# A two-layer hybrid decoder trunk: new orders of work on four engines, a split of the first loads, and a later place for the last attention unit's weighted values

## The diff under test

On TensorE, `att_values(c, 3)` moves from ahead of the projection `Z_` to behind it, ahead of `Z_ + 1`. On VectorE, `out_att(c, 2)` moves ahead of `keys(n, 1)` and `out_hgrn(c, 1)`. On ScalarE, `decay` and `exp_prev(c, 2)` move forward, ahead of `exp_cur(c, 1)` and `exp_bk(n, 1)`; `state_bf(c, 1)` moves behind `copy_v(n, 0)`. On GpSimd, `head_norm(c, 1)` goes ahead of both `queries`, and the first weight loads are issued at other places of step 0. The constants are split over two semaphores, the first (identity and `g_pre`) enough for the first tile's transposes; the load of `g_post` and the first load of the residual move into step 0.

```diff
@@ -162,6 +162,7 @@
         pcb, pmsb = pc.bitcast(BF16), pms.bitcast(BF16)
 
 
+        s_const0 = sem("const0")
         s_const = sem("const")
         s_gpost = sem("gpost")
 
@@ -243,7 +244,7 @@
         s_yn = sem("yn")
         s_yx = sem("yx")
 
-        n_const = 9
+        n_const0, n_const = 2, 7
         N_RECAST = len(GROUPS) + 4
 
         def steps():
@@ -284,15 +285,14 @@
                     sp.dma_start(out=Wout[:, h], in_=w1_out[:, h]).then_inc(s_wo[1][h], 16)
 
                 load_x(0)
-                for t_, c_ in ((ident, c_ident), (tribf, c_tribf), (mprev, c_mprev), (mcur, c_mcur), (m0, c_m0),
-                               (gpre, g_pre_t), (lbt, lb_t)):
+                for t_, c_ in ((ident, c_ident), (gpre, g_pre_t)):
+                    sp.dma_start(out=t_[:], in_=c_).then_inc(s_const0, 16)
+                for t_, c_ in ((m0, c_m0), (lbt, lb_t), (tribf, c_tribf), (mprev, c_mprev), (mcur, c_mcur)):
                     sp.dma_start(out=t_[:], in_=c_).then_inc(s_const, 16)
                 sp.dma_start(out=ghead[:].rearrange("p l v -> p (l v)"), in_=g_head.rearrange("(o l) v -> o (l v)", o=1).partition_broadcast(128)).then_inc(s_const, 16)
                 sp.dma_start(out=esink[:].rearrange("p l v -> p (l v)"), in_=sinks.rearrange("(o l) v -> o (l v)", o=1).partition_broadcast(128)).then_inc(s_const, 16)
-                sp.dma_start(out=gpost[:], in_=g_post[0:1, :].partition_broadcast(128)).then_inc(s_gpost, 16)
                 load_cs(0)
                 load_cs(1)
-                load_xr(0)
                 load_x(1)
                 for n, c, d in steps():
                     edge = n == NT - 1
@@ -328,6 +328,9 @@
                         load_group(V_ + 1, s_PV, 2 * NT)
                     if d == NT - 1:
                         load_wout(1)
+                    if n == 0:
+                        sp.dma_start(out=gpost[:], in_=g_post[0:1, :].partition_broadcast(128)).then_inc(s_gpost, 16)
+                        load_xr(0)
                     if c is not None:
                         sp.wait_ge(s_Oa, 4 * (c + 1))
                         sp.dma_start_transpose(out=OT[:, 8:16, :], in_=O_bf[:, 1024:2048]).then_inc(s_OT[1], 16)
@@ -449,7 +452,7 @@
                     if part == 1:
                         ins.then_inc(s_Y, 1)
 
-                pe.wait_ge(s_const, 16 * n_const)
+                pe.wait_ge(s_const0, 16 * n_const0)
                 X(0)
                 for n, c, d in steps():
                     if n is None:
@@ -460,6 +463,8 @@
                         proj_T(n, F_, P0, s_F)
                         after(pe, s_zs, 4 * n - 2)
                         proj_T(n, F_ + 1, P1, s_F)
+                    if c == 0:
+                        pe.wait_ge(s_const, 16 * n_const)
                     if c is not None:
                         pe.wait_ge(s_kk, 2 * (c + 1))
                         pe.wait_ge(s_qq, 2 * c + 1)
@@ -538,11 +543,12 @@
                             X(n + 1)
                         pe.wait_ge(s_u, 2 * n + 1)
                         proj(n, V_ + 1, P1, s_PV)
-                    if c is not None:
-                        att_values(c, 3)
                     if n is not None:
                         pe.wait_ge(s_V, 2 * n + 1)
                         proj(n, Z_, P0, s_PZ)
+                    if c is not None:
+                        att_values(c, 3)
+                    if n is not None:
                         pe.wait_ge(s_V, 2 * n + 2)
                         proj(n, Z_ + 1, P1, s_PZ)
                         if d is not None:
@@ -651,11 +657,11 @@
                         act.wait_ge(s_q2, 3 * (g + 1))
                         act.activation(out=tR[:, (i - 2) * 512:(i - 1) * 512], in_=(P2, P3)[i - 2], func=AF.Tanh, scale=0.5).then_inc(s_tZ, 1)
 
+                square_x(0)
                 act.wait_ge(s_const, 16 * n_const)
                 act.activation(out=esink[:], in_=esink[:], func=AF.Exp).then_inc(s_lbe, 1)
                 act.wait_ge(s_lb, 1)
                 act.activation(out=C1[:], in_=C1[:], func=AF.Exp).then_inc(s_lbe, 1)
-                square_x(0)
                 for n, c, d in steps():
                     if n is not None:
                         tanh_f(n, 0)
@@ -675,14 +681,14 @@
                         copy_va(n)
                         tanh_q(n, 0)
                     if c is not None:
+                        if not last(c):
+                            decay(c)
                         exp_cur(c, 1)
+                        exp_prev(c, 2)
                     if n is not None:
                         exp_bk(n, 1)
                         exp_bq(n, 1)
                     if c is not None:
-                        if not last(c):
-                            decay(c)
-                        exp_prev(c, 2)
                         square_o(c, 1)
                     if n is not None:
                         if n + 1 < G:
@@ -693,13 +699,14 @@
                         if not last(c):
                             state_bf(c, 0)
                         exp_prev(c, 3)
-                        if not last(c):
-                            state_bf(c, 1)
                         exp_cur(c, 3)
                     if d is not None:
                         square_y(d)
                     if n is not None:
                         copy_v(n, 0)
+                    if c is not None and not last(c):
+                        state_bf(c, 1)
+                    if n is not None:
                         copy_v(n, 1)
                         for i in range(4):
                             tanh_z(n, i)
@@ -862,6 +869,9 @@
                         after(dve, s_Oa, 4 * g)
                         dve.scalar_tensor_tensor(out=gate_a[:, hs], in0=tR[:, hs], scalar=1.0, in1=(P2, P3)[i - 2], op0=ALU.add, op1=ALU.mult).then_inc(s_zs, 1)
 
+                norm_x(0)
+                dve.wait_ge(s_const0, 16 * n_const0)
+                copy_xT(0)
                 dve.wait_ge(s_const, 16 * n_const)
 
                 dve.tensor_tensor(out=C1[:], in0=lbt[:, 1, :], in1=lbt[:, 0, :], op=ALU.subtract).then_inc(s_lb, 1)
@@ -871,8 +881,6 @@
                 dve.wait_ge(s_lb, 3)
                 dve.reciprocal(out=C1[:], in_=C1[:]).then_inc(s_lb, 1)
                 dve.wait_ge(s_lb, 4)
-                norm_x(0)
-                copy_xT(0)
                 for n, c, d in steps():
                     if n is not None:
                         key_gate(n, 0)
@@ -915,11 +923,12 @@
                         silu_q(n, 1)
                         if n + 1 < G:
                             norm_x(n + 1)
+                    if c is not None:
+                        out_att(c, 2)
                     if n is not None:
                         keys(n, 1)
                     if c is not None:
                         out_hgrn(c, 1)
-                        out_att(c, 2)
                     if n is not None and n + 1 < G:
                         copy_xT(n + 1)
                     if d is not None:
@@ -1018,9 +1027,8 @@
                 pool.memset(nhalf[:], -0.5).then_inc(s_set, 1)
                 pool.wait_ge(s_set, 1)
                 rstd(0, ssx, rx, D, s_sqx, s_rxa, s_rx, s_xn)
-                for j in (QA_ + 1, KV_, Q_, Q_ + 1):
+                for j in (QA_ + 1, KV_, Q_):
                     load_group(j)
-                pool.wait_ge(s_const, 16 * n_const)
                 FIRST_RECAST = 4
                 qav = qa[:].rearrange("p (j g t c) -> p j g t c", j=8, g=2, t=2)
                 kav = ka[:].rearrange("p (a r) -> p a r", a=2)[:, :, 0:64].rearrange("p a (t c) -> p a t c", t=2)
@@ -1028,40 +1036,42 @@
                     if n is not None:
                         rotate(n, 0, qav[:, :, 0], 8)
                     if n == 0:
+                        load_group(Q_ + 1)
+                    if n is not None:
+                        rotate(n, 1, qav[:, :, 1], 8)
+                    if n == 0:
                         load_group(V_)
-                    if n is not None:
-                        rotate(n, 1, qav[:, :, 1], 8)
                     if c is not None:
                         head_norm(c, 0)
+                    if n is not None:
+                        rotate(n, 2, kav, 2)
                     if n == 0:
                         load_group(V_ + 1)
-                    if n is not None:
-                        rotate(n, 2, kav, 2)
-                    if n == 0:
                         load_group(Z_)
                     if c is not None and not last(c):
                         state_decay(c, 0)
                         state_decay(c, 1)
                     if n is not None and n + 1 < G:
                         rstd(n + 1, ssx, rx, D, s_sqx, s_rxa, s_rx, s_xn)
+                    if c is not None:
+                        head_norm(c, 1)
+                    if n is not None:
+                        queries(n, 0)
+                        queries(n, 1)
                     if n == 0:
```

(30 more changed lines are left out.)

## The computation

```python
# x (16, 2048, 1024) float32, DEPTH = 2 layers
def hybrid_layer(x, w_in, w_out, g_pre, g_post, lb, g_head, sinks):
    h = rms_norm(x, g_pre)
    proj = jnp.einsum('bsd,de->bse', h, w_in)                  # 1024 -> 6400
    q_h, f_h, i_h, z_h, q_a, k_a, v_a, z_a = jnp.split(proj, SPLIT_POINTS, axis=-1)
    o_h = hgrn2(q_h, f_h, i_h, lb)       # chunkwise gated recurrence, 8 heads of 128, state 128x128
    o_h = rms_norm(o_h, g_head).reshape(B, S, HG_WIDTH).astype(z_h.dtype) * jax.nn.silu(z_h)
    pos = jnp.arange(S)
    q_a = rotary(q_a.reshape(B, S, 16, 64), pos)
    k_a = rotary(k_a.reshape(B, S, 2, 64), pos)
    v_a = v_a.reshape(B, S, 2, 64)
    o_a = sliding_window_attention(q_a, k_a, v_a, sinks).astype(z_a.dtype) * jax.nn.silu(z_a)
    y = jnp.einsum('bse,ed->bsd', jnp.concatenate([o_h, o_a], axis=-1), w_out)   # 2048 -> 1024
    return x + rms_norm(y, g_post)
```

## Baseline

| | before |
|---|---|
| median of 3 runs | 2802.95 us (2696.11 to 2827.99) |
| profiled execution, own time | 2695.71 us |
| its span, slowest core | 2694.2 us (all cores 2683.3 to 2694.2) |
| TensorE busy in matmuls | 2432.9 us, 90% |
| VectorE busy | 1815.9 us, 67% |
| ScalarE busy | 1331.1 us, 49% |
| GpSimd busy | 1327.6 us, 49% |
| mean granted TensorE clock | 0.956 |

### Its profile

The page is one execution under the profiler, slowest core; times in us unless marked ns, Lnnn a source line. Parts: engine busy times, 40 slices in busy tenths (PEclk is TensorE's granted clock), DMA queues, the critical chain, the costliest instruction groups (busy, mean ns, idle before and its releaser), DMA issues.

```text
span 2694.2 us, 68313 instructions; the slowest of 8 cores (2683.3 to 2694.2 us)
## 1 busy us (share of the span) xinstructions
PE 2432.9 (90%) x20832; PEld 1435.1 (53%) x20832; DVE 1815.9 (67%) x4664; ACT 1331.1 (49%) x2279; POOL 1327.6 (49%) x1498
## 2 busy tenths in 40 slices
PE   3489999999999999999998999999999999999996
PEld 2255555555555555555555555555555555555553
DVE  1177676676677667667667767767767777776774
ACT  1145455455455455445455555545545545544542
POOL 2154555554555555454545455445455545545543
PEclk8699999999999999999999999999999999999998
DMA  9932644635554532332574232232233234133122
GB/s 162 143 64 57 111 87 79 113 80 93 105 96 82 113 82 46 79 77 47 127 229 132 63 82 63 62 82 63 61 79 75 50 82 82 46 78 83 50 67 60
DMA packets 360835, 231.01 MB, mean 86 GB/s; under 512 B 298400, under 2 KB 333728, under 8 KB 358688
## 3 DMA queue, kind: packets, MB, share of 16 engines
q1 hardware_dynamic: 325152, 192.05, 30.3%
q0 software_dynamic: 35328, 34.61, 9.7%
HBM read 157.38 MB, written 50.86 MB: 77 GB/s over the span
## 4 chain that ended last, share of the span: by engine, by line
PE 32%; DVE 23%; issue 22%; POOL 13%; ACT 6%; DVEq 1%; DMA 1%; ACTq 1%; POOLq 1%; SPq 0%
PE P L369 20%; PE P L360 9%; DVE lf L744 6%; POOL S L997 5%; DVE O_bf L802 4%; POOL rq L969 3%; POOL qqT L975 3%; DVE S L789 3%; DVE O_bf L847 2%; DVE tR L830 2%; DVE Mm L737 1%; ACT EK L587 1%; DVE tR L831 1%; POOL rq L967 1%; ACT L577 1%
## 5 line engine op out<-in xcount | busy, mean ns | idle before, releaser
L369 PE MATMUL P<-Win,xT 128*128 128x512 bf16 (+1 forms) x4608 | 1094.3, 391 | 31.6 <-DMA Win<-w_in 29.0
L369 PEld LDWEIGHTS P<-Win,xT 128*128 128x128 bf16 x4608 | 448.1, 103 | 519.9 <-issue 152.9
L360 PE MATMUL P<-xT,Win 128*128 128x128 bf16 x8192 | 496.0, 221 | 10.8 <-DMA Win<-w_in 9.2
L360 PEld LDWEIGHTS P<-xT,Win 128*128 128x128 bf16 x8192 | 477.8, 99 | 41.0 <-issue 12.3
L448 PE MATMUL P<-Wout,OT 128*128 128x512 bf16 x2048 | 485.6, 380 | 3.2 <-DVE tY L854 2.0
L986 POOL TENSOR_TENSOR qa<-tR 128x256 bf16<-128x256 f32 x128 | 94.0, 734 | 542.9 <-DVE tR L828 542.9
L448 PEld LDWEIGHTS P<-Wout,OT 128*128 128x128 bf16 x2048 | 191.8, 98 | 218.0 <-issue 7.8
L847 DVE SCALAR_TENSOR_TENSOR O_bf<-pms,rden,gate_a 128x64 bf16<-128x64 f32 x1024 | 220.1, 276 | 65.5 <-DVE rden L841 65.3
L649 ACT ACTIVATE tT<-P 128x512 f32<-128x512 f32 x128 | 76.4, 597 | 379.8 <-PE P L369 379.8
L997 POOL TENSOR_TENSOR S<-S,ab 128x512 f32<-128x512 f32 x120 | 124.5, 1037 | 274.9 <-ACT ab L597 274.9
L1004 POOL TENSOR_TENSOR xr<-xr,tY 128x1024 f32<-128x1024 f32 x64 | 150.3, 2348 | 202.0 <-DVE tY L854 202.0
(11 more groups left out here) (95 smaller groups left out, 4040.3 us busy)
## 6 DMA issues: line engine op xcount, KB each, us to landing
xt<-x SPq DMA_DIRECT2D x64, 512.0 KB, 4.1
xr<-x SPq DMA_DIRECT2D x64, 512.0 KB, 3.8
x<-xr SPq DMA_DIRECT2D x32, 512.0 KB, 3.4
out<-xr SPq DMA_DIRECT2D x32, 512.0 KB, 3.0
Win<-w_in POOLq DMA_DIRECT2D x12, 1024.0 KB, 21.2
w_in<-w_in POOLq DMA_DIRECT2D x12, 1024.0 KB, 12.7
Win<-w_in SPq DMA_DIRECT2D x12, 1024.0 KB, 10.9
Wout<-w_out POOLq DMA_DIRECT2D x2, 2048.0 KB, 18.7
```

The source lines that it names most:

```text
L360: ins = pe.matmul(bank[:, hh * 128:(hh + 1) * 128], lhsT=Wg[j][:, c, hh * 128:(hh + 1) * 128], rhs=xT[:, c, :], start=(c == 0), stop=(c == 7))
L369: ins = pe.matmul(bank[:, 0:w], lhsT=xT[:, c, :], rhs=Wg[j][:, c, :], start=(c == 0), stop=(c == 7))
```

## Measured

The kernel now needs 8.5% less time.

| | before | after |
|---|---|---|
| median, 4 runs each | 2749.53 us (2695.68 to 2827.99) | 2467.01 us (2465.25 to 2468.96) |
| ratio | | 0.9151, 95% interval 0.9129 to 0.9173 |
| span of the profiled execution, slowest core | 2694.2 us | 2463.7 us |
| TensorE busy | 2432.9 us | 2339.3 us |
| TensorE idle (span less busy) | 261.3 us | 124.4 us |

The kernel is 8.5% faster.

A forecast was written before the change was run, and what follows sets the result against it. TensorE was taken to bound the kernel, its matmuls filling 90% of the span. 116.7 + 94 + 9.8, about 220 us off 2694.2, gave near 2475; 15 us left for small waits made 2490 us, between 2455 and 2600.

The forecast's parts named there:

- the wait lies on TensorE's path and comes back whole: Ahead of the last attention unit's weighted values: TensorE's waits of about 2.05 us in 57 of 64 steps, 116.7 us, go.
- the wait costs more than its length: Behind each such TensorE wait: granted clock 0.50 for 3.3 us, costing 1.65 us more each time.
- why VectorE was late: In the step shown: norm_x waits 1.46 us for GpSimd, which stood 4.52 us for the decay factor; out_att(2) ends at 2001.8.
- the change attacks the wait three times: At TensorE's wait: out_att(2) follows norm_x, ending near 1999.1; the decay comes earlier; one projection in front buffers 1.7 us.
- The start: At the start: TensorE's 9.8 us wait for queries behind GpSimd's weight issues goes, as the loads move behind them.
- The earlier constants give little: At the first tile: the weights still pace it, so loading constants earlier brings little; no size given.
- the loss to the clock: Behind the waits for the shared bank: 1.65 us lost at half clock over 57 steps, 94 us.
- the 15 us kept for small waits in place of the old one: On TensorE: 15 us left for new waits, above all fourth gate projections for norm_y and Z_ + 1 for values' second copy.
- The chain through GpSimd, VectorE and ScalarE: Rival: this chain sets the step, the 2 us reappear elsewhere; about 2700 us, up to 2760; slower by over 2%: 0.02.

## Afterwards

### Why the prediction was right, and which terms were off

The main cause of the 8.5% is this. In the kernel before, TensorE stood about 2 us idle in 57 of 64 steps ahead of the last attention unit's weighted values, because VectorE read the unit before too late out of the PSUM bank that the units share, and in the middle of the run the granted clock fell to 0.50 behind 45 of 55 of these gaps. The change takes the gap away (116.7 us of this wait became 11.6), and with it the falls (154 us at 0.50 in the middle of the run became none).

The prediction said that the wait lies on TensorE's path and comes back whole. That holds: the kernel is bound by TensorE, and idle time on it fell by 136.9 us, from 261.3 to 124.4 of the profiled span; 111 of the 136.9 are waits for that bank.

It said that the wait costs more than its length, since the clock behind it is 0.50. With nine matmuls that compute nothing put into the gap, so that only its idleness went, the kernel took 2630.07 us (ratio 0.9732, interval 0.9688 to 0.9777) and ran at 1.00 in the middle. The Trainium skill, "TensorE: Matmul & The Clock Gate", section "Part 1: The HAM clock gate", says that the throttled clock is the default and that activity lifts it; by that rule a filled gap can keep the clock up, and the run agrees.

The size of this term was off. The prediction took the loss of 1.65 us behind all 57 waits, 94 us; the record of the clock shows 45 stretches in the middle, 154 us, half of which is 77 us. One step was read and taken for all: steps of 38.9 us, without the fall, stood among those of 40.6.

It read why VectorE was late: norm_x waits for GpSimd, and GpSimd for the state's decay factor from ScalarE. That was right, and it is most of the story. It left out that norm_x, the scaling of the next tile by VectorE, was itself long: 1.68 us as the median before and 0.75 after, 0.9 us of the lateness. It ran beside GpSimd's product for the queries before and ahead of it after; whether that is the reason no run shows. With that one exponential moved earlier in the kernel before, and nothing else, the time was 2506.04 us (ratio 0.9296). In the changed kernel with only the moves on TensorE and VectorE put back, it was 2476.43 us (ratio 0.9164).

It said that the change attacks the wait three times, and gave the three no prices. They don't add. VectorE's earlier read alone gave 2516.06 us, TensorE's later place alone 2539.12, the decay factor alone 2506.04, each from 2696: savings of 180, 157 and 190 us. The whole change, which has the 14 us of the start and three smaller moves besides, saves 229. Any one of the three takes the 2 us gap away or below half a microsecond in most steps, and then the falls of the clock go too; the next finds little left.

The start was put at 9.8 us, for the queries that stood behind GpSimd's weight issues. With the changes of the start alone the kernel took 2681.43 us, 14.3 less. The earlier constants give little, as it said: the first projection starts at 18.55 us instead of 30.34, but the second tile's at 111.35 instead of 110.70, as the weights pace the first tile. TensorE's waits for weights rose from 38.2 to 56.6 us and ate most of the 21.8 us by which its wait for normed input fell.

Two terms missed by most. One is the loss to the clock, 94 us for 77. The other is the 15 us kept for small waits in place of the old one: they came to nothing. The wait of the attention gate's projection for norm_y (the post norm) is not among TensorE's waits after the change, though it was 18.8 us with VectorE's move alone; nor is one for the second copy of the values. The small waits that did come, 12.9 us ahead of a score for the exponential, replaced 16.8 us of the same kind.

Of the 230.5 us by which the profiled span became shorter, 207.2 lie in the 59 steps from the fifth copy of the transposed input to the last (2365.2 and 2158.0 us). TensorE's idle time there fell from 146.6 to 27.6 us, which is 119; its busy time fell by 88, of which 73 are the loss to the clock behind the 43 stretches that lie there, and 15, a quarter of a microsecond a step, are less busy time for the same matmuls, which no run lays to one move. The prediction had no term for these 15 us. The other 23 us lie ahead of these steps and behind them; the start's changes alone shortened the profiled span by 16.6 us. The forecast of 2490 us came out 23 above the measured 2467. That it came so near is in part luck: the 17 us too many for the clock made up for as much of what the other terms left out.

The chain through GpSimd, VectorE and ScalarE, which the prediction feared would set the step, didn't. In the chain that ended last GpSimd's share went from 13% to 0%, and TensorE is busy for 99% of the middle of the run.

### What to carry to other kernels

Read what the busiest engine's clock does behind a gap that recurs, and add that loss to the gap before pricing a move; but count in how many of the repeats it falls. Follow a short wait back through the engines that are half idle: here a 0.20 us exponential on an engine busy for 49% of the time held 7% of the run, since every engine's list is fixed in order. When several moves attack the same wait, don't add up what each would save: here the best of three alone gave 190 us and all of them, with the start, 229.

### What the runs showed of the hardware

In the middle of the run before, 45 of the 55 gaps of 2.0 to 2.4 us ahead of the last unit's weighted values were followed by a stretch of 3.4 us at half clock, which began within 1.4 us of the gap's end. Shorter gaps in the middle were followed by none, in any of the runs: not the 0.2 to 0.4 us, one or two a step, that were left with TensorE's or VectorE's move alone, nor the 12 gaps of 0.8 to 1.6 us of the changed kernel. No run had gaps between 1.6 and 1.9 us there.

VectorE's scaling of 128x1024 elements took 1.68 us in one order of work and 0.75 in another, on operands of the same shape.

Useless matmuls in a gap paid: 2.1 us of them in nearly every step made the kernel 2.7% faster.

In the profiled execution of the changed kernel all eight cores were busy with matmuls for 98 to 99% of the middle of the run at a granted clock of 1.00, which is 2.4 GHz (0.980 to 0.987 over the whole span). The Trainium skill, "TensorE: Matmul & The Clock Gate", section "Part 1: The HAM clock gate", says to budget 1.95 GHz for sustained dense matmuls on all cores with the default power profile. The measured 1.00 decides for this execution.
